# A hybrid attention and Fourier encoder block on eight cores: where a chunk's background makes the next chunk's queries

**Profiler page.** One profiled execution on the slowest core, in us unless ns is written; L12 is line 12 of the kernel. 1 busy time (PEld: TensorE's weight loads), 2 busy tenths in 40 slices (PEclk: granted clock), 3 DMA queues, 4 the chain that ended last, 5 costly groups with the idle time before them and its releaser, 6 DMA issues.

```text
span 2517.5 us, 82771 instructions; the slowest of 8 cores (2506.2 to 2517.5 us)
## 1 busy us (share of the span) xinstructions
PE 2222.3 (88%) x29881; PEld 1209.5 (48%) x30224; DVE 1168.4 (46%) x2872; ACT 2107.0 (84%) x2337; POOL 637.9 (25%) x1065
## 2 busy tenths in 40 slices
PE   4977899989998999998989899898989898999886
PEld 3544444444454445444544445454545454554443
DVE  3765566556765666556655651313222212222212
ACT  3546777878787878887878789999999999999996
POOL 2781333233423342233323330201010101010100
PEclk7988999999999999999999999999999999999999
DMA  9934222222122212222112111001010101010100
GB/s 271 311 112 154 68 77 77 72 81 72 57 72 73 83 61 67 74 73 73 65 64 80 66 39 36 27 28 38 18 45 10 45 10 45 11 45 11 44 2 35
DMA packets 81573, 169.44 MB, mean 67 GB/s; under 512 B 15776, under 2 KB 36000, under 8 KB 81184
## 3 DMA queue, kind: packets, MB, share of 16 engines
q1 hardware_dynamic: 81184, 164.12, 19.7%
HBM read 120.04 MB, written 44.04 MB: 65 GB/s over the span
## 4 chain that ended last, share of the span: by engine, by line
PE 38%; ACT 25%; issue 11%; POOL 11%; DVE 10%; DMA 2%; another core or an unknown queue 1%; SPq 1%; DVEq 1%; ACTq 0%; POOLq 0%
ACT arena L809 24%; PE psum L623 13%; PE psum L649 13%; PE psum L794 3%; PE psum L757 3%; POOL arena L1102 2%; PE psum L699 2%; DVE arena L1001 2%; POOL arena L1096 1%; POOL arena L1097 1%; POOL arena L1099 1%; POOL arena L1101 1%; DMA ysp<-arena 1%; DVE arena L921 1%; PE psum L674 1%
## 5 line engine op out<-in xcount | busy, mean ns | idle before, releaser
L809 ACT ACTIVATE arena<-psum 128x1024 bf16<-128x1024 f32 x2048 | 1980.4, 1054 | 221.2 <-PE psum L623 172.2
L623 PE MATMUL psum<-arena 64*128 64x256 bf16 x8192 | 830.9, 280 | 111.0 <-ACT arena L809 103.4
L649 PE MATMUL psum<-arena 128*128 128x65 bf16 x16384 | 894.1, 198 | 1.1 <-ACT arena L809 0.7
L649 PEld LDWEIGHTS psum<-arena 128*128 128x128 bf16 x16384 | 639.7, 99 | 453.7 <-issue 453.4
L623 PEld LDWEIGHTS psum<-arena 64*128 64x128 bf16 x8192 | 258.9, 95 | 572.4 <-issue 550.1
L794 PE MATMUL psum<-arena 128*128 128x512 bf16 x656 | 213.1, 381 | 16.8 <-DVE arena L984 13.0
L1065 DVE TENSOR_TENSOR arena<-psum,arena 128x512 f32<-128x512 f32 x96 | 66.2, 690 | 318.0 <-PE psum L794 270.7
L1019 DVE COPY arena<-psum 128x512 f32<-128x512 f32 x96 | 66.2, 690 | 304.2 <-PE psum L757 242.6
L1148 POOL TENSOR_SCALAR arena<-arena 128x8 f32<-128x8 f32 x48 | 9.6, 201 | 657.6 <-DVE arena L994 656.2
L1096 POOL TENSOR_TENSOR arena<-arena 128x128 f32<-128x128 f32 (+1 forms) x96 | 61.1, 637 | 418.6 <-DVE arena L1001 321.0
L1126 POOL TENSOR_SCALAR arena<-arena 128x1 f32<-128x1 f32 x96 | 21.4, 223 | 527.7 <-DVE arena L913 490.3
(11 more groups left out here) (88 smaller groups left out, 2210.4 us busy)
## 6 DMA issues: line engine op xcount, KB each, us to landing
arena<-xs SPq DMA_DIRECT2D x80, 512.0 KB, 3.6
arena<-xp SPq DMA_DIRECT2D x64, 512.0 KB, 5.0
yp<-arena SPq DMA_DIRECT2D x32, 512.0 KB, 2.7
hts<-arena SPq DMA_DIRECT2D x48, 256.0 KB, 4.9
arena<-hts SPq DMA_DIRECT2D x24, 512.0 KB, 3.6
arena<-w_in SPq DMA_DIRECT2D x32, 256.0 KB, 7.2
yo<-arena SPq DMA_DIRECT2D x16, 512.0 KB, 2.6
arena<-mt SPq DMA_DIRECT2D x24, 256.0 KB, 4.2
```

Source lines behind the costliest of these rows:

```text
L623: ins = e.matmul(bank(b)[:, o:o + 256], kT[jb][64 * ab:64 * ab + 64, kt * 128:(kt + 1) * 128], qT[C % 2][64 * ab:64 * ab + 64, hp, :], sta ...
L649: ins = e.matmul(acc(H, t, ab), pT[i % 3][:, o:o + 128], vx[jb][:, kt, ab, :], start=(kt == 0 and t == 0 and ab == 0), stop=(kt == nkt(C) ...
L809: e.activation(pT[i % 3][:, 0:512 * len(g)], bank(S_BASE[i % 2], len(g)), AF.Exp, scale=0.125).then_inc(S["ex"], 1)
```

**Old kernel.**

- median of 3 runs (lowest to highest): 2519.04 us (2518.43 to 2522.09)
- the profiled execution, its span: 2519.03 us, 2517.5 us on the slowest core (core 4)
- spans of the cores: 2506.2 to 2517.5 us
- TensorE busy: 2222.3 us (88%)
- ScalarE busy: 2107.0 us (84%)
- VectorE busy: 1168.4 us (46%)
- GpSimd busy: 637.9 us (25%)
- mean granted TensorE clock, core 4: 0.961

**Reference program.**

```python
def _mixer_layer(x, ln_w, w_in, q_norm, k_norm, w_f, b_f, w_out):
    h = _rmsnorm(x, ln_w)
    proj = jnp.einsum("bsd,de->bse", h, w_in)
    q, k, v, g_a, u_f, g_f = jnp.split(proj, SPLITS, axis=-1)
    q = _apply_rope(_rmsnorm(q.reshape(B, S, N_Q_HEADS, HEAD_DIM), q_norm), cos, sin)
    k = _apply_rope(_rmsnorm(k.reshape(B, S, N_KV_HEADS, HEAD_DIM), k_norm), cos, sin)
    y_attn = _block_attention(q, k, v) * jax.nn.silu(g_a)
    y_four = _fourier_mix(u_f, w_f, b_f) * jax.nn.silu(g_f)
    y = jnp.concatenate([y_attn, y_four], axis=-1)
    return x + jnp.einsum("bse,ed->bsd", y, w_out)
```

**Modification.** The order of jobs in `window(C)` changes; no job is added, dropped or altered. Both query projections now come in the first half, right behind the first output projection half, with `qq` and `qn` close behind each. `qt` of the two tiles stays near the end, and `ga` of the next chunk moves to where more of the other work is already done. `fx` 0 and 1 move behind the gates' products, and `eg` of the first attention gate moves ahead of `fo` 1.

```diff
     add(prev, ("yt", B + 1))
     add(True, ("tg", "gf", C, 0), *parts("gf", C, 1))
     add(nxt, ("hl", C + 1))
-    add(True, ("fx", C, 0), ("eg", "gf", C, 0), ("tg", "gf", C, 1))
+    add(True, ("eg", "gf", C, 0), ("tg", "gf", C, 1))
     add(prev, *parts("out", B, 0))
-    add(True, ("fx", C, 1), ("eg", "gf", C, 1))
+    add(True, ("eg", "gf", C, 1))
     add(nxt, *parts("q", N))
+    add(True, ("fx", C, 0))
+    add(nxt, ("qq", N))
+    add(nxt, *parts("q", N + 1))
+    add(True, ("fx", C, 1))
+    add(nxt, ("qn", N), ("qq", N + 1))
     add(prev, *parts("out", B, 1))
-    add(nxt, ("qq", N))
     add(True, ("fo", C, 0))
     add(prev, ("os", B))
-    add(nxt, *parts("q", N + 1))
+    add(nxt, ("qn", N + 1))
+    add(prev, *parts("out", B + 1, 0), ("of", B))
     add(True, ("fx", C, 2))
-    add(nxt, ("qn", N))
-    add(prev, *parts("out", B + 1, 0), ("of", B))
-    add(nxt, ("qq", N + 1))
+    add(nxt, *parts("ga", N))
+    add(nxt, ("tg", "ga", N))
     add(True, ("fx", C, 3))
-    add(nxt, *parts("ga", N))
+    add(nxt, ("qt", N))
     add(prev, *parts("out", B + 1, 1))
-    add(nxt, ("tg", "ga", N))
+    add(nxt, ("eg", "ga", N))
     add(True, ("fo", C, 1))
-    add(nxt, ("qn", N + 1))
     add(prev, ("os", B + 1))
-    add(nxt, ("qt", N), *parts("ga", N + 1), ("eg", "ga", N), ("tg", "ga", N + 1))
+    add(nxt, *parts("ga", N + 1), ("tg", "ga", N + 1))
     add(prev, ("of", B + 1))
     add(nxt, ("qt", N + 1), ("eg", "ga", N + 1))
```

**Estimate beforehand.** TensorE was taken to set the pace in prompt chunks, ScalarE in sample chunks. Sum: 2519 - 52 (query-transpose wait) - 2 (sample chunks) + 4 (VectorE hold and sooner load) = 2469 us, range 2450 to 2496.

**Effect.** Slower: a run takes 3.7% more time than it did.

The changed kernel takes 2611.49 us against 2518.85 us for the kernel before in the same comparison: a ratio of 1.0366 (95% interval 1.0355 to 1.0378), 93 us slower. The ratio leaves out the executions in which one die ran at a lower granted clock. The forecast was 2469 us.

What follows compares the result with a forecast made beforehand.

Steps and rivals of the forecast that it cites:

- TensorE's wait for the rotated queries, 3.6 us a chunk, would go.: Prompt chunks, query transposes at the second `qt` (L740): the wait, 54.4 us over 15 chunks, should go.
- It would give 3.5 us of each of 15 prompt chunks, 52 us.: Prompt chunks: removing the query-transpose wait saves 3.5 us a chunk, 15 x 3.5 = 52 us.
- In the sample chunks the change would do nothing much, 2 us of gain at most, since ScalarE bounds them.: Sample chunks: ScalarE bounds, so the gain is 2 us at most.
- VectorE might be held by the early scaling behind GpSimd, 0.3 us a chunk.: Second `qn` waits behind GpSimd's first-tile rotation, holding evictions and TensorE; with the sooner load, 15 x 0.3 = 4 us.
- the wrong rival: Early `qn` blocks VectorE, background banks stay full: 3.6 us a chunk returns as eviction waits, load 0.5; 2526 us; slower 0.06.
- The first projection follows its load sooner.: First `q` follows its tiles' load sooner; cost shared with the VectorE hold, 0.3 us a chunk, 4 us in all.

**Why the prediction was wrong.**

**The main cause.** The change put two tanh of the gates right behind the projections that feed them, and the forecast's sum has no term for it. ScalarE runs the tanh and the attention's exps in one order. It stands at such a tanh until TensorE has finished the projection and VectorE has evicted it, then the next exp is late, and TensorE, which issues scores only two groups ahead, stands for the exp. For the tanh of the next chunk's first attention gate one attention group was left between projection and tanh instead of 7 (prompt) or 11 (sample); a single step from one exp to the next grew by 2.9 us in every prompt chunk and by 2.8 us in every sample chunk. For that of the second Fourier gate one was left instead of 2 or 4; this cost a net 0.9 us in a prompt chunk and a step of 2.0 us in a sample chunk. With the changed order kept and only these two tanh moved three to five groups back, the kernel fell from 2611 to 2548 us: 64 of the 93 us. With the kernel before and only these two moved forward, the time rose by 125 us, to 2644 us. So the move of the two tanh is enough by itself for a slower kernel, and undoing it gives back the larger part. The Trainium skill, Perfetto Trace Analysis, section "Per-engine timelines", says of the execution queues that "ACT/DVE/GPSIMD are strict FIFO". The trace agrees: no exp passed the waiting tanh in the 2.05 us that ScalarE stood idle.

**Step by step.**

- *TensorE's wait for the rotated queries, 3.6 us a chunk, would go.* Right: 52.0 us of it between 300 and 1490 us went to nothing at that line.
- *It would give 3.5 us of each of 15 prompt chunks, 52 us.* Wrong: the size of this term failed. In the kernel before ScalarE stood still just ahead of it, for the tanh of the last gate, from 848.4 to 851.2 us of core 4; TensorE's wait of 3.50 us ended at 853.7 us. The tanh and the two exps behind it, whose scores were there already, covered most of that wait, so that ScalarE (L844 the tanh, L809 the exps) then stood for TensorE for only 1.31 us:

```profile
851.24 0.63 ACT L844 ACTIVATE arena<-arena 128x512 f32<-128x512 f32 x1 [2.85 <-DVE arena L1019]
851.77 1.92 ACT L809 ACTIVATE arena<-psum 128x1024 bf16<-128x1024 f32 x2
...
855.01 1.02 ACT L809 ACTIVATE arena<-psum 128x1024 bf16<-128x1024 f32 x1 [1.31 <-PE psum L623]
```
  After the change ScalarE's 2.85 us were as long as ever, and TensorE waited 2.48 us for exp instead of 3.50 us for the rotation. The same place in the changed kernel (L749 the gate's projection, L743 the transposes, L1022 the projection's eviction, L847 the tanh, L626 the next scores):

```profile
878.21 0.38 PE L749 MATMUL psum<-arena 128*128 128x512 bf16 x1
878.42 0.39 PE L743 MATMUL psum<-arena 128*128 128x128 bf16 x4
878.76 0.69 DVE L1022 COPY arena<-psum 128x512 f32<-128x512 f32 x1 [1.15 <-PE psum L749]
...
879.60 0.63 ACT L847 ACTIVATE arena<-arena 128x512 f32<-128x512 f32 x1 [2.85 <-DVE arena L1022]
...
881.28 0.40 PE L626 MATMUL psum<-arena 64*128 64x256 bf16 x4 [2.48 <-ACT arena L812]
```
  The transposes (L743) now follow at once, and the stop comes at the next scores (L626). From the exp behind that tanh to the end of the chunk a prompt chunk took 3.95 us instead of 5.22 us (medians), 1.3 us less, so the removal was worth about 15 x 1.3 = 20 us. That tanh was the dearer stop: in the changed kernel with the two other tanh moved, moving it and its product four to six groups later took a further 58 us off. That ScalarE's stop is what kept the 52 us away is read from the traces; no run moved this tanh alone in the kernel before.
- *In the sample chunks the change would do nothing much, 2 us of gain at most, since ScalarE bounds them.* Wrong. ScalarE is busy 98% of the time there (1590 to 2400 us of the trace of before), and from this the forecast took only that there was little to gain. For what ScalarE itself executes it also means that each wait in its own queue is lost time. The diff moves two of its jobs, and the forecast priced them at nothing. This is the step that turned the sign: seven chunks became 4.6 us longer, 32 us, and the same two jobs made the prompt chunks longer.
- *VectorE might be held by the early scaling behind GpSimd, 0.3 us a chunk.* The mechanism exists but not where it was put. With the second scaling alone moved about four groups earlier in the kernel before, VectorE stood 3.9 us a chunk and the kernel took 2588 us; with the powers early too, as in the change, that wait was absent. The changed kernel's one wait of VectorE for GpSimd, 17.7 us in 14 chunks, is for the norm of a sample tile. As the way to a slower time it was the wrong rival: what came true was an order of jobs that the diff shows and the forecast did not price.
- *The first projection follows its load sooner.* It was put at part of 0.3 us a chunk. Only the first chunk shows more: it grew by 9.4 us. There no output projection lies between, and the trace has one wait of 3.0 us of TensorE for the load, one of 7.0 us at the transposes for the rotation (5.2 us before), and 5.7 us of waits for exp (2.1 us before). No run undid this by itself, so its cause stays open. The first chunk still took 109.1 us with two tanh moved.

**What is left.** 93 us are 9 in the first chunk, 49 in the 15 other prompt chunks, 32 in seven sample chunks; these are means of the eight cores and make 90, and the other 3 come from taking the slowest core. Moving the two tanh back gives the 32 and 30 of the 49. With them moved, the prompt chunks are still 1.3 us longer than before the change on average. The trace of that kernel shows one longer wait of TensorE, for a bank eviction that stands on VectorE behind a wait of 1.3 us for a norm from GpSimd (TensorE waits 2.4 us a chunk against 0.8 us in the changed kernel); this was read from the trace and not isolated by a run. With the third tanh moved as well the changed kernel takes 2489 us, 1.3% less than the kernel before. No run moved the three tanh in the kernel before, so how much of this the earlier query work brings is not shown.

**What to carry to other kernels.**

When a reorder moves a job that one engine executes between those of the critical loop, count the distance from its producer in steps of that loop, for every job the diff moves and not only for the one it is about; in the two kernels here, with scores issued two steps ahead, a distance of 0 or 1 stopped the engine for 1.2 to 2.9 us, a distance of 2 for 0.3 or 0.6 us, and one of 4 or more not at all. Before a wait is booked as a gain, look at what the other engines do in and just before those microseconds: of a wait of 3.5 us only the 1.3 us came back in which the engine of the loop had run out of work. In an order that was hit by several waits, each fix or shift uncovers the next, so move one job at a time after any automatic placement, not before it.

**What the runs showed of the hardware.**

TensorE's granted clock fell after stops, whoever had caused them. After the 3.7 us in which it did almost nothing in the kernel with the second scaling alone moved earlier, and after the tanh's stop in the changed kernel, the clock was 0.50 and 0.59 of full speed, the 1.2 GHz level for all or most of the stretch; ahead of the stop in the changed kernel it was 1.00 (core 4; window, its length, busy time of PE, PEld, DVE, ACT, POOL, then the clock):
```profile
875.40:879.10 3.70, 0.10 (x4) 0.05 (x2) 2.42 (x10) 0.90 (x1) 1.54 (x2) 0.78 0.24 85
879.10:884.00 4.90, 4.90 (x35) 1.94 (x37) 3.14 (x7) 2.05 (x2) 4.24 (x8) 0.50 0.01 3
```
```profile
870.00:879.00 9.00, 8.75 (x110) 4.03 (x107) 5.87 (x12) 6.06 (x6) 4.14 (x8) 1.00 0.47 167
881.50:888.00 6.50, 6.06 (x76) 3.33 (x72) 1.11 (x6) 6.19 (x7) 0.00 (x0) 0.59 0.66 198
```
There four score matmuls take 0.61 us instead of 0.39, and a group without background takes 1.09 us instead of 0.90; this agrees with the 0.7 us by which groups 1 to 4 of a prompt chunk together grew after the change (medians). The mean clock was 0.96 in the changed kernel and 0.98 with the three tanh moved (0.97 in the kernel before; means of the cores).

A chain of small jobs on GpSimd decides when VectorE is free: one power of 128x8 took 1.65 us and one rotation six operations of about 0.74 us, and where a VectorE job waits for such a result, every eviction queued behind it waits too: in the kernel with the second scaling alone moved earlier VectorE stood 3.87 us for the power, and TensorE 3.60 us for the eviction behind it.
